# First tile's delta recurrence interleaved with the second tile's chain, and the second tile's decay matrices with the first chain

### What does this kernel compute?

```python
def step(s, xs):                                   # one chunk of tokens
    qc, kc, vc, bc, gc = xs
    gcum = jnp.cumsum(gc, axis=1)
    ...
    gamma = jnp.where(incl, jnp.exp(jnp.where(incl, dg, 0.0)), 0.0)      # decay matrix
    kk = jnp.einsum('bihk,bjhk->bhij', kc, kc)
    a = jnp.where(strict, kk * gamma * beta, 0.0)
    ...
    sol = triangular_solve(a + eye, rhs)            # the "chain"
    u, w = sol[..., :dv], sol[..., dv:]
    v_new = u - jnp.einsum('bhik,bhkv->bhiv', w, s) # from here on: the recurrence
    qk = jnp.where(incl, jnp.einsum('bihk,bjhk->bhij', qc, kc) * gamma, 0.0)
    o = einsum(qh, s) + einsum(qk, v_new)
    s = jnp.exp(g_last) * s + einsum(kh, v_new)
```

### Which lines change?

Tile 1's `setup` moves beside tile 0's chain, two rounds in; tile 0's `rec` moves beside tile 1's chain, one round in. `PTg`, `KtG` and `VtG` get one buffer per tile, with the waits for their reuse set back a block. The descriptor scratch of the software DMA queue is set to 8192 bytes. The first and last of the four squarings, which use half a bank pair, now take one PSUM bank per product and not two. One turn of the sample rows' vector work in block 0 ends later.

```diff
+def behind(n, gen):
+    for _ in range(n):
+        yield
+    yield from gen
...
-        nc = bass.Bass("TRN2", target_bir_lowering=False)
+        nc = bass.Bass("TRN2", target_bir_lowering=False, dynamic_dma_scratch_size=8192)
...
-        TTf = sbt("TTf", [128, 1024]); PTg = sbt("PTg", [128, 1024])
+        TTf = sbt("TTf", [128, 1024]); PTgT = [sbt(f"PTg{i}", [128, 1024]) for i in range(2)]
-        KtG = sbt("KtG", [128, 1024]); VtG = sbt("VtG", [128, 1024])
+        KtGT = [sbt(f"KtG{i}", [128, 1024]) for i in range(2)]; VtGT = [sbt(f"VtG{i}", [128, 1024]) for i in range(2)]
...
 def act_setup
-            if before:
-                E.wait_ge("sgm", (before, 1))
+            if blk:
+                E.wait_ge("sgm", ((blk - 1, tau), 1))
...
 def pe_chain
-                ba = E.take(("la", key, l), 2, "lv_ca" if l < 3 else "lv_a", (key, l))
-                bb = E.take(("lb", key, l), 2, "lv_cb" if l < 3 else "lv_b", (key, l))
+                n = hi - lo
+                ba = E.take(("la", key, l), n // 128, "lv_ca" if l < 3 else "lv_a", (key, l))
+                bb = E.take(("lb", key, l), n // 128, "lv_cb" if l < 3 else "lv_b", (key, l))
...
 def dve_chain
             if before:
-                E.wait_ge("mo", (before, 2)); E.wait_ge("rec_mm", before)
+                E.wait_ge("mo", (before, 2))
+            if blk:
+                E.wait_ge("rec_mm", ((blk - 1, tau), g))
...
 def act_chain
-            if before:
-                E.wait_ge("rtl", before)
+            if blk:
+                E.wait_ge("rtl", ((blk - 1, tau), g))
...
 def mixers
-            r = ret(E, blk)
+            r, last = ret(E, blk), NT - 1
             merge_with(post, setup(E, blk, 0), *([snorm(E)] if blk == S_NORM else []))
-            for tau in range(NT):
-                merge_with(post, chain(E, blk, tau, 0), chain(E, blk, tau, 1), r, *([gn(E, blk)] if tau == NT - 1 else []))
-                merge_with(post, *([setup(E, blk, tau + 1)] if tau + 1 < NT else []), rec(E, blk, tau, 0), rec(E, blk, tau, 1))
+            merge_with(post, chain(E, blk, 0, 0), chain(E, blk, 0, 1), r, behind(2, setup(E, blk, last)))
+            merge_with(post, chain(E, blk, last, 0), chain(E, blk, last, 1), behind(1, rec(E, blk, 0, 0)), behind(1, rec(E, blk, 0, 1)), r, gn(E, blk))
+            merge_with(post, rec(E, blk, last, 0), rec(E, blk, last, 1))
             merge_with(post, r, rn(E, blk))
             merge(post)
```

More of the change, by code:

```diff
@@ L460, in write_program @@
         V1s, V2s = N0, N0T
-        TTf = sbt("TTf", [128, 1024]); PTg = sbt("PTg", [128, 1024])
+        TTf = sbt("TTf", [128, 1024]); PTgT = [sbt(f"PTg{i}", [128, 1024]) for i in range(2)]
         QTdT = [sbt(f"QTd{i}", [128, 1024]) for i in range(2)]
-        KtG = sbt("KtG", [128, 1024]); VtG = sbt("VtG", [128, 1024])
+        KtGT = [sbt(f"KtG{i}", [128, 1024]) for i in range(2)]; VtGT = [sbt(f"VtG{i}", [128, 1024]) for i in range(2)]
+        PTg, KtG, VtG = PTgT[0], KtGT[0], VtGT[0]
         rtl = sbt("rtl", [128, 1024]); vnw = sbt("vnw", [128, 1024])
@@ L826, in dve_smix @@
                                                  op0=ALU.mult, op1=ALU.add).then_inc(*K.to("s_sr", (b, h)))
-                yield
                 if b < NS:
@@ L1500, in act_setup @@
             gsm, key = gsmT[tau], (blk, tau)
-            before = tau_before(blk, tau) if key != (0, 0) else None
             b = K.bank(("su", key))
@@ L1519, in act_setup, with lv_half @@
             yield
+        def lv_half(key, l, a):
+            b = K.bank(key) * 512
+            return h4(PS[:, b:b + 1024])[:, :, a, :] if l in (1, 2) else h3(PS[:, b:b + 512])
         def pe_chain(E, blk, tau, g):
@@ L1554, in pe_chain @@
                     wb = WB[g][:, hh * 256: hh * 256 + 256]
-                    E.e.matmul(PS[:, ba * 512 + hh * 256 + lo: ba * 512 + hh * 256 + hi], lhsT=wb[:, 0:128], rhs=wa[:, lo:hi], start=True, stop=True)
-                    ins = E.e.matmul(PS[:, bb * 512 + hh * 256 + lo: bb * 512 + hh * 256 + hi], lhsT=wa[:, 0:128], rhs=wb[:, lo:hi], start=True, stop=True)
+                    E.e.matmul(PS[:, ba * 512 + hh * n: ba * 512 + (hh + 1) * n], lhsT=wb[:, 0:128], rhs=wa[:, lo:hi], start=True, stop=True)
+                    ins = E.e.matmul(PS[:, bb * 512 + hh * n: bb * 512 + (hh + 1) * n], lhsT=wa[:, 0:128], rhs=wb[:, lo:hi], start=True, stop=True)
                 ins.then_inc(*K.to("lv_mm", (key, l)))
@@ L1593, in dve_chain @@
             if before:
-                E.wait_ge("mo", (before, 2)); E.wait_ge("rec_mm", before)
+                E.wait_ge("mo", (before, 2))
+            if blk:
+                E.wait_ge("rec_mm", ((blk - 1, tau), g))
             E.e.tensor_tensor(out=N0[g][:, :], in0=pb(K.bank(("kk", key))), in1=GBm[:, sl], op=ALU.mult).then_inc(*K.to("n0", key))
-            E.e.tensor_tensor(out=PTg[:, sl], in0=pb(K.bank(("qk", key))), in1=D1[:, sl], op=ALU.mult).then_inc(*K.to("ptg", key))
-            E.e.tensor_tensor(out=h3(KtG[:, sl]), in0=h3(pbb(K.bank(("kt", key)), 512)), in1=gsm[:, 32 + g * 4:36 + g * 4].unsqueeze(2).to_broadcast([128, 4, 128]),
+            E.e.tensor_tensor(out=PTgT[tau][:, sl], in0=pb(K.bank(("qk", key))), in1=D1[:, sl], op=ALU.mult).then_inc(*K.to("ptg", key))
+            E.e.tensor_tensor(out=h3(KtGT[tau][:, sl]), in0=h3(pbb(K.bank(("kt", key)), 512)), in1=gsm[:, 32 + g * 4:36 + g * 4].unsqueeze(2).to_broadcast([128, 4, 128]),
                               op=ALU.mult).then_inc(*K.to("ktg", key))
@@ L1618, in dve_chain @@
                     continue
-                pva = h4(PS[:, K.bank(("la", key, l)) * 512: K.bank(("la", key, l)) * 512 + 1024])
-                pvb = h4(PS[:, K.bank(("lb", key, l)) * 512: K.bank(("lb", key, l)) * 512 + 1024])
+                pva, pvb = lv_half(("la", key, l), l, 1), lv_half(("lb", key, l), l, 1)
                 E.wait_ge("lv_mm", (key, l))
-                E.e.tensor_tensor(out=wav[g][:, :, 1, :], in0=pva[:, :, 1, :], in1=wav[g][:, :, 1, :], op=ALU.add).then_inc(*K.to("lv_a", (key, l)))
-                E.e.tensor_tensor(out=wbv[g][:, :, 1, :], in0=pvb[:, :, 1, :], in1=wbv[g][:, :, 1, :], op=ALU.add).then_inc(*K.to("lv_b", (key, l)))
+                E.e.tensor_tensor(out=wav[g][:, :, 1, :], in0=pva, in1=wav[g][:, :, 1, :], op=ALU.add).then_inc(*K.to("lv_a", (key, l)))
+                E.e.tensor_tensor(out=wbv[g][:, :, 1, :], in0=pvb, in1=wbv[g][:, :, 1, :], op=ALU.add).then_inc(*K.to("lv_b", (key, l)))
             for l in range(3):
@@ L1640, in act_chain @@
             E.wait_ge("ktg", key)
-            if before:
-                E.wait_ge("rtl", before)
-            E.e.activation(out=VtG[:, sl], in_=pbb(K.bank(("kt", key)), 512, 512), func=AF.Copy).then_inc(*K.to("vtg", key))
+            if blk:
+                E.wait_ge("rtl", ((blk - 1, tau), g))
+            E.e.activation(out=VtGT[tau][:, sl], in_=pbb(K.bank(("kt", key)), 512, 512), func=AF.Copy).then_inc(*K.to("vtg", key))
             yield
@@ L1652, in act_chain @@
                     continue
-                pva = h4(PS[:, K.bank(("la", key, l)) * 512: K.bank(("la", key, l)) * 512 + 1024])
-                pvb = h4(PS[:, K.bank(("lb", key, l)) * 512: K.bank(("lb", key, l)) * 512 + 1024])
+                pva, pvb = lv_half(("la", key, l), l, 0), lv_half(("lb", key, l), l, 0)
                 E.wait_ge("lv_mm", (key, l))
@@ L1659, in act_chain @@
                     E.wait_ge("wa", (key, 1)); E.wait_ge("wb", (key, 1))
-                E.e.activation(out=wav[g][:, :, 0, :], in_=pva[:, :, 0, :], func=AF.Copy).then_inc(*K.to("lv_ca", (key, l)))
+                E.e.activation(out=wav[g][:, :, 0, :], in_=pva, func=AF.Copy).then_inc(*K.to("lv_ca", (key, l)))
                 if l:
                     E.wait_ge("lv_b", (key, l))
-                E.e.activation(out=wbv[g][:, :, 0, :], in_=pvb[:, :, 0, :], func=AF.Copy).then_inc(*K.to("lv_cb", (key, l)))
+                E.e.activation(out=wbv[g][:, :, 0, :], in_=pvb, func=AF.Copy).then_inc(*K.to("lv_cb", (key, l)))
             for l in range(3):
@@ L1696, in pe_rec @@
                 E.e.matmul(o, lhsT=SGb[:, h * 128:(h + 1) * 128], rhs=QTd[:, h * 128:(h + 1) * 128], start=True, stop=False)
-                E.e.matmul(o, lhsT=vnw[:, h * 128:(h + 1) * 128], rhs=PTg[:, h * 128:(h + 1) * 128], start=False, stop=True)
-                ins = E.e.matmul(pb(b4, 128, hh * 128), lhsT=KtG[:, h * 128:(h + 1) * 128], rhs=vnw[:, h * 128:(h + 1) * 128], start=True, stop=True)
+                E.e.matmul(o, lhsT=vnw[:, h * 128:(h + 1) * 128], rhs=PTgT[tau][:, h * 128:(h + 1) * 128], start=False, stop=True)
+                ins = E.e.matmul(pb(b4, 128, hh * 128), lhsT=KtGT[tau][:, h * 128:(h + 1) * 128], rhs=vnw[:, h * 128:(h + 1) * 128], start=True, stop=True)
             ins.then_inc(*K.to("rec_mm", key))
@@ L1707, in dve_rec @@
             E.wait_ge("rt0", key); E.wait_ge("vtg", key)
-            E.e.tensor_tensor(out=rtl[:, sl], in0=rtl[:, sl], in1=VtG[:, sl], op=ALU.add).then_inc(*K.to("rtl", key))
```

(1 more changed line is left out.)

### What did one profiled run look like?

How to read it: one execution, slowest core, us unless ns; L and a number is a source line. 1 busy time by engine, 2 the same in 40 slices (tenths; PEclk the granted TensorE clock), 3 DMA queues, 4 the chain that set the end, 5 groups by cost and what they waited for, 6 DMA issues and landing times.

```text
span 3209.4 us, 57839 instructions; the slowest of 8 cores (3187.3 to 3209.4 us)
## 1 busy us (share of the span) xinstructions
PE 2152.3 (67%) x19093; PEld 1746.4 (54%) x19093; DVE 1733.3 (54%) x3545; ACT 1413.5 (44%) x3207; POOL 191.8 (6%) x287
## 2 busy tenths in 40 slices
PE   1665454576755877776786678666866696769684
PEld 1444353455544656655575557555755585557573
DVE  1244343566525655666666656665666656665531
ACT  0242554435513355445534653464436443744220
POOL 2111001000011000000000000000010000100000
PEclk9787665678887989898988889888988897889797
DMA  8999799855297543666266626662667265725459
GB/s 124 196 208 177 117 176 198 140 171 171 84 195 179 192 152 106 207 220 208 93 214 218 210 80 205 218 218 79 214 196 239 73 221 184 256 73 190 148 172 85
DMA packets 313070, 546.15 MB, mean 170 GB/s; under 512 B 47872, under 2 KB 201040, under 8 KB 312768
## 3 DMA queue, kind: packets, MB, share of 16 engines
q1 hardware_dynamic: 188720, 416.26, 42.7%
q0 software_dynamic: 124064, 126.19, 21.3%
HBM read 532.87 MB, written 77.93 MB: 190 GB/s over the span
## 4 chain that ended last, share of the span: by engine, by line
PE 38%; DVE 21%; DMA 13%; issue 11%; ACT 11%; SPq 5%; DVEq 1%; ACTq 0%; POOL 0%; POOLq 0%
PE PS L404 20%; PE PS L413 5%; PE PS L2021 3%; DMA wslot<-w_in 3%; DVE tmpA_p L1294 3%; DMA wslot<-scr 2%; DMA scr<-wslot 2%; DMA wslot<-w_up 1%; DVE hnT_p L388 1%; SPq L765 1%; DMA XF_p<-sgdn 1%; DMA wslot<-w_down 1%; ACT xn_p L364 1%; PE PS L809 1%; PE PS L1555 1%
## 5 line engine op out<-in xcount | busy, mean ns | idle before, releaser
L404 PE MATMUL PS<-hnT_p,wslot 128*128 128x256 bf16 x7424 | 961.2, 290 | 122.5 <-DVE hnT_p L388 48.6
L404 PEld LDWEIGHTS PS<-hnT_p,wslot 128*128 128x128 bf16 x7424 | 750.8, 104 | 270.7 <-issue 142.4
L1294 DVE SCALAR_TENSOR_TENSOR tmpA_p<-CIN_p,cw,tmpA_p 128x256 f32<-128x256 f32 x576 | 279.0, 484 | 61.7 <-DVE tmpA_p L1294 1.4
L2021 PE MATMUL PS<-wslot,FA_p 128*128 128x256 bf16 x1408 | 171.3, 280 | 56.6 <-DMA wslot<-scr 26.7
L2021 PEld LDWEIGHTS PS<-wslot,FA_p 128*128 128x128 bf16 x1408 | 139.6, 101 | 80.0 <-issue 60.7
L2130 DVE TENSOR_TENSOR FA_p<-tmpA_p,PS 128x256 bf16<-128x256 f32 x176 | 73.0, 418 | 194.3 <-PE PS L404 129.6
L1555 PE MATMUL PS<-WA_p,WB_p 128*128 128x128 bf16 (+1 forms) x512 | 103.9, 261 | 76.8 <-ACT WA_p L1660 34.5
L396 PE MATMUL PS<-ident_b,xn_p 128*128 128x128 bf16 x400 | 40.4, 281 | 150.2 <-DVE xn_p L379 150.1
L413 PE MATMUL PS<-wslot,FA_p 128*128 128x256 bf16 x1024 | 130.8, 281 | 12.5 <-DVE FA_p L1905 11.2
L2106 DVE TENSOR_TENSOR XF_p<-XF_p,PS 128x256 f32<-128x256 f32 x128 | 53.5, 418 | 157.0 <-PE PS L2021 131.0
L1291 DVE TENSOR_SCALAR tmpA_p<-CIN_p,cw 128x256 f32<-128x256 f32 x192 | 67.0, 349 | 127.5 <-ACT CIN_p L1241 124.2
(11 more groups left out here) (448 smaller groups left out, 4648.1 us busy)
## 6 DMA issues: line engine op xcount, KB each, us to landing
wslot<-scr SPq DMA_DIRECT2D x638, 512.0 KB, 4.6
scr<-wslot SPq DMA_DIRECT2D x58, 512.0 KB, 7.8
wslot<-w_in POOLq DMA_DIRECT2D x36, 512.0 KB, 21.5
XF_p<-cmk POOLq DMA_DIRECT2D x16, 1024.0 KB, 6.5
wslot<-scr SPq DMA_DIRECT2D x28, 384.0 KB, 6.2
ORX_p<-xp POOLq DMA_DIRECT2D x8, 1024.0 KB, 6.7
XF_p<-xp POOLq DMA_DIRECT2D x8, 1024.0 KB, 7.0
yp<-XF_p POOLq DMA_DIRECT2D x8, 1024.0 KB, 8.9
```

The lines of the kernel that those rows point to most:

```text
L404: ins = E.e.matmul(pb(b, ntok), lhsT=wv(t, k, ncols, j * 128, 128), rhs=src[:, k * ntok:(k + 1) * ntok], start=(k == 0), stop=(k == nk - 1))
L1294: E.e.scalar_tensor_tensor(out=CACC[r][:], in0=CIN[cc % 8][:, i:i + TB], scalar=cw[:, i * 24 + cc:i * 24 + cc + 1], in1=CACC[r][:], op0=AL ...
L2021: ins = E.e.matmul(pb(b, WC)[0:P.tw, :], lhsT=P.FA[:, kk * P.tb + tau * P.tw: kk * P.tb + (tau + 1) * P.tw], rhs=wv(tiles[g][1], k, WC, 0, ...
```

### How fast was the old version?

| | |
|---|---|
| time, median of 3 runs | 3237.46 us |
| profiled execution | 3210.97 us |
| its span, slowest core | 3209.4 us |
| spans of the 8 cores | 3187.3 to 3209.4 us |
| granted TensorE clock, mean of the slowest core | 0.834 |
| TensorE busy | 2152.3 us (67%) |
| VectorE busy | 1733.3 us (54%) |
| ScalarE busy | 1413.5 us (44%) |
| DMA, bytes moved | 546.15 MB, mean 170 GB/s |

### What was expected?

The prediction took TensorE's idle time in the mixer's dependent rounds, about 25 us a block, as what could be won; 15 us a block times 7 blocks, 105 us, with block 0 nothing, gave 3130 us, range 3075 to 3205.

### What happened to the run time?

Run time went up by 1.4%.

The kernel became slower: 3287.03 us (median, 3259.11 to 3375.67) against 3232.59 us before (the median of four runs now); the ratio is 1.0143, with a 95% interval of 1.009 to 1.0197. In some executions of every kernel here the cores of one die run at a lower clock and the time is longer; all ratios leave these out, while medians and ranges keep them in. The forecast was 3130 us.

A forecast was written before the change was run, and what follows sets the result against it.

The forecast's parts named there:

- the removed stretch: Mixer stage between the two tiles' chains: about 29 us, TensorE busy 27.7 us with feed-forward matmuls that move into the second chain.
- there was room: End of second chain and last recurrence: previous block's work ends at 1668 us, so the down projection fits the bare rounds.
- TensorE's 25 us of idle time: From the removed stretch to the branch products: 106 us less 80.7 us busy, about 25 us a block winnable.
- 15 us of it after deductions: Gain taken per block, after idle last recurrence, setup work and a weight wait; times 7 blocks, 105 us.
- the setup's 3 us in the first chain: Second tile's setup adds some 3 us of vector and exponential work to the first chain, by estimate.
- The way to no gain that was named: Second chain's rounds stretch by all they take in, VectorE and weight loads setting their length; 5 us a block left, 3200 us.
- Block 0, taken as nothing: First block, where the DMA engines are nearly full: counted as no gain.
- Buffers per tile, single banks and the smaller descriptor scratch: Single-bank products in two of four squarings free some PSUM banks; the smaller scratch costs nothing that could be priced.

### Why was the prediction wrong?

The main cause: the removed stage, between the two tiles' chains, had been the place where the previous block's feed-forward work ran densely, and without it that work ends so late that half of its down projection and its final norm fall into the second tile's recurrence. That recurrence went from 6.8 to 26.8 us in the mean of blocks 2 to 7, counted from 0 (to 41.4 us in block 1). Its first matmuls stand behind two down products that wait for weights (6.03 us of waiting and 6.29 us of work in block 5 of one core), two more products run between its matmuls (2.4 us each), and its last vector product stands behind the final norm, for which TensorE waited 5.0 us. These 20.0 us are more than the whole loss of 13.6 us a block (342.3 against 328.7): up to the second inverse a block had won 6.9 us. With the previous block's work held back during that recurrence and the norm behind it, and nothing else changed, the recurrence took 8.5 us, a block 332.2 us, 10.1 us less, and the kernel 3182.97 us, 0.9905 times the kernel before (the change as it stands: 1.0143 times). The 3.5 us a block that stay are the held work and what it delays (7.0 us in the rest of the block, 1.5 us in the norm, 1.7 us in the recurrence) less the 6.7 us won up to the second inverse. With the 14 turns of the removed stage (a turn is one step of the previous block's work, two go into each round) given back between the chains, the recurrence was 6.8 us again, but a block took 337.2 us: taking the late work out of the recurrence, one way or the other, did not make these blocks faster than before. How much of it the late weights alone cost, with the products where they are, no run prices.

- Right: the removed stretch was full of feed-forward matmuls, which don't go away. Between the chains 29.8 us were saved, and they had to be found again elsewhere.
- Wrong, and the step that turned the sign: that there was room, so that the down projection would move into the bare rounds (those without a turn left to take) at the end of the second chain and the last recurrence would stay mostly bare. In block 5 on one core, four of the eight down products came in the second chain's last two rounds, and four, with weights that took 9.64 us to come and the final norm, in the recurrence. No turns had been counted: by the program the previous block's work has 72 up to its last down product, and the stages up to the end of the second chain now hold 68 (82 before), so four products were bound to fall behind it.
- Wrong: that TensorE's 25 us of idle time, from the removed stretch to the branch products, could be won, 15 us of it after deductions. The 6.9 us up to the second inverse are what was. The idle time of rounds that wait for their own chain was hardly room: the second chain's idle time on TensorE was 12.9 us before and 12.5 us after, at 60 and 76 us of length. With the setup moved alone, six more turns in the second chain made it 9.8 us longer, 1.6 us each and nearly the 1.75 us that they take when they run alone.
- Mis-sized: the setup's 3 us in the first chain were 6.6 us (45.3 to 51.9), and the same 51.9 us came with the setup moved alone. In block 5, VectorE is busy 38.7 of 51 us there and ScalarE 31.4 us (34.4 and 27.9 of 45 before), which fits with the chain's own steps queueing behind it, but no run takes the two apart. The prediction gave no row for its 3 us. Left out of the sum: the first recurrence's steps in the second chain, 6.5 us when it was moved alone. Both moves, with the lost turns given back between the chains, cost 12.0 us in the chains and saved 5.3 us between them.
- The way to no gain that was named, rounds of the second chain that stretch by what they take in, was real and priced about right for the chains: 5 us a block still won, where 6.9 us were up to the second inverse. It left out the last recurrence, where the 20.0 us were lost. That VectorE and the weight loads set the rounds' length is not shown: in block 5 VectorE was busy 42.4 of 60 us of the second chain before and 48.6 of 76 us after, a smaller share, and the weight loads took 41.5 and 54.0 us, about the same one.
- Block 0, taken as nothing, gave 24 us (654.2 to 630.0). With the order put back it took 654.5 us, so the order did that too; neither move alone gave it (659.1 us with the first recurrence moved alone, 647.4 us with the second setup moved alone), and the reason stays open. In the run with the work held back, the gain on the kernel before lies in blocks 0 and 1 (623.0 and 337.4 us against 654.2 and 371.7); the later blocks, at 332.2 us, are still slower than 328.7 us. That this run beat the kernel before is thus no sign that the predicted gain was there.
- Buffers per tile, single banks and the smaller descriptor scratch were rightly given no price, taken together: with the old order and all of these kept the kernel took 1.0016 times the time before (0.9992 to 1.0039).

### What carries over to other kernels?

When a stage is taken out of a round-robin schedule, count what else its rounds carried, and follow the filler to its new last turn: where it ends, its waits stand in the queues ahead of whatever critical step shares the round. Idle time inside a dependent chain isn't room for a filler until that is measured: compare what a turn costs alone with what it costs there (here 1.75 and 1.6 us). A filler that is late may be cheaper held back behind the critical step than mixed into it: here the held work cost 8.0 us behind the recurrence, and mixed in it had lengthened it by 18.3 us.

### What did the runs show of the hardware?

Two sizes were not expected, both of one block on one core. TensorE's idle time in the second chain stayed at 12.5 to 12.9 us whether it was busy 47.06 us of 60 or 63.50 us of 76. And with four down products held back the DMA engines moved 336 GB/s for the 9 us of the short recurrence, after which the products ran without a wait for weights (the branch products behind them waited 2.40 us); with the products mixed in, the DMA engines moved 233 GB/s over 29 us and TensorE waited 6.0 us for weights.
